# Router logits from the unnormed x2, the gate folded into the output weights, and the projection's blocks by halves

**Profiler page.** The page is one execution under the profiler, slowest core; times in us unless marked ns, Lnnn a source line. Parts: engine busy times, 40 slices in busy tenths (PEclk is TensorE's granted clock), DMA queues, the critical chain, the costliest instruction groups (busy, mean ns, idle before and its releaser), DMA issues.

```text
span 1158.4 us, 15405 instructions
## 1 busy us (share of the span) xinstructions
PE 995.8 (86%) x6060; PEld 506.9 (44%) x6060; DVE 451.9 (39%) x801; ACT 215.5 (19%) x410; POOL 124.4 (11%) x138
## 2 busy tenths in 40 slices
PE   4797999999999988899888999942699999999910
PEld 1585345555555444655456444421233333333300
DVE  5553110510104199958676222245022212222137
ACT  5300100011002320565464111110001000010011
POOL 1001000000000011200100122211000000000046
PEclk9898999999999999789899999975899999999965
DMA  9727740100101000007100010017977657647566
GB/s 386 275 81 221 190 145 8 55 30 27 54 1 55 0 2 3 2 1 301 63 1 1 10 45 36 37 55 285 377 282 298 241 194 300 235 173 306 211 222 249
DMA packets 47071, 158.11 MB, mean 136 GB/s; under 512 B 3178, under 2 KB 27770, under 8 KB 41507
## 3 DMA queue, kind: packets, MB, share of 16 engines
q1 hardware_dynamic: 32864, 98.09, 22.6%
q10 hardware_dynamic: 6628, 33.24, 7.5%
q0 software_dynamic: 7520, 25.95, 6.9%
HBM read 227.26 MB, written 21.23 MB: 215 GB/s over the span
## 4 chain that ended last, share of the span: by engine, by line
PE 80%; DVE 10%; DMA 3%; issue 3%; POOL 2%; ACT 2%; ACTq 0%; SPq 0%; DVEq 0%; POOLq 0%
PE psum L1404 17%; PE psum L1782 14%; PE psum L1701 10%; PE psum L1769 7%; PE psum L1400 7%; PE psum L1398 3%; PE psum L1616 2%; PE psum L1645 2%; PE psum L1757 2%; DMA region_d<-in_gate_up 2%; POOL region_a L521 2%; PE psum L1366 1%; PE psum L1658 1%; PE psum L1620 1%; ACT region_d L672 1%
## 5 line engine op out<-in xcount | busy, mean ns | idle before, releaser
L1404 PE MATMUL psum<-region_b,region_c 128*128 128x512 f32 x480 | 210.5, 597 | 0.0
L1404 PEld LDWEIGHTS psum<-region_b,region_c 128*128 128x128 f32 x480 | 90.7, 191 | 111.1 <-issue 110.4
L1782 PE MATMUL psum<-region_d,region_c 128*64 128x512 f32 x384 | 87.5, 609 | 8.8 <-DMA region_d<-in_gate_up 8.8
L1782 PE MATMUL psum<-region_a,region_c 128*64 128x512 f32 x384 | 86.8, 605 | 0.9 <-ACT region_c L740 0.9
L1701 PE MATMUL psum<-region_c,region_d 128*128 128x512 f32 x192 | 86.9, 596 | 0.0
L1400 PE MATMUL psum<-region_c,region_b 128*128 128x384 f32 (+1 forms) x256 | 83.6, 489 | 0.0
L1278 DVE TENSOR_TENSOR region_d<-region_d,psum 128x256 f32<-128x256 f32 x24 | 10.1, 421 | 164.4 <-ACT region_d L750 164.4
L1400 PEld LDWEIGHTS psum<-region_c,region_b 128*128 128x128 f32 x256 | 48.5, 190 | 34.2 <-issue 0.2
L1272 DVE TENSOR_TENSOR region_c<-psum,region_e 128x1024 f32<-128x1024 f32 x24 | 29.4, 1224 | 71.4 <-PE psum L1769 71.4
L750 ACT ACTIVATE region_d<-psum 128x256 f32<-128x256 f32 x24 | 9.2, 383 | 253.5 <-PE psum L1782 253.5
L1701 PEld LDWEIGHTS psum<-region_c,region_d 128*128 128x128 f32 x192 | 35.9, 190 | 43.7 <-issue 43.5
(11 more groups left out here) (339 smaller groups left out, 1254.5 us busy)
## 6 DMA issues: line engine op xcount, KB each, us to landing
region_a<-in_gate_up SPq DMA_DIRECT2D x24, 2048.0 KB
region_d<-in_gate_up SPq DMA_DIRECT2D x24, 2048.0 KB
region_a<-in_down ACTq DMA_DIRECT2D x24, 1024.0 KB
region_d<-in_down ACTq DMA_DIRECT2D x24, 1024.0 KB
region_d<-in_ada_w SPq DMA_DIRECT2D x16, 1024.0 KB, 7.1
y_d<-region_c ACTq DMA_DIRECT2D x24, 512.0 KB, 3.0
region_c<-in_w_in SPq DMA_DIRECT2D x6, 1536.0 KB, 7.2
region_d<-in_x SPq DMA_DIRECT2D x4, 1024.0 KB, 10.3
```

The costliest lines, as they stand in the source:

```text
L1404: mm = pe.matmul(bank(u % WIN_BANKS), ring[:, k, m * P:(m + 1) * P], hT[:, k, 512 * h:512 * h + 512], start=(k == 0), stop=(k == KD - 1))
L1782: mm = pe.matmul(bank(j % 2)[SUB * c:SUB * c + SUB], rowT[j % 2][:, k, SUB * c:SUB * c + SUB], wgu[2 * (j % 2) + c][:, k], start=(k == 0), ...
```

**Timings so far.**

| | us |
|---|---|
| median of 3 runs | 1157.66 |
| lowest, highest | 1148.7, 1159.64 |
| profiled execution, its own time | 1160.24 |
| its span in the trace | 1158.4 |
| TensorE busy (share of the span) | 995.8 (86%) |
| VectorE busy | 451.9 (39%) |
| ScalarE busy | 215.5 (19%) |
| GpSimd busy | 124.4 (11%) |

**Task.**

```python
mix = jnp.concatenate([o_fox, o_s5, o_hgrn], axis=-1) @ w_out[layer]
x = x + g_m * mix                                             # "x2" in the kernel
h = rms_norm(x, norm_ffn_w[layer]) * (1 + sc_f) + sh_f        # "h2"
x = x + g_f * moe_ffn(h, router_w, router_b, ...)
# inside moe_ffn:
logits = (t @ router_w + router_b).astype(F32)                # t = h by tokens; 16 experts
probs = jax.nn.softmax(logits, axis=-1)                       # then two experts of one group for each token
```

**Patch.** The output weights are now scaled by row and by gate in one operation on VectorE (`fold`). The addition to x2 reads the projection from PSUM, half a block at a time. TensorE transposes x2 itself; scale and norm weight are multiplied into the router weights, the shift's part of the logits comes from one product of ones with the shifted router weights (`bias_mm`), and the reciprocal root multiplies the finished logits. The normed block h2, which the experts read, is made beside this, for the last block after the logits' maxima are subtracted.

```diff
+            for v, src in ((a2c, mod_d[4]), (b2c, mod_d[3]), (nfc, A["norms"][1])):          # GpSimd
+                pool.dma_start(v, src.rearrange("(k p) -> p k", p=P), allow_slow_non_contiguous=True).then_inc(sem("cols2_in"), 16)
...
+            pool.tensor_tensor(shift_w, router_w, b3(b2c, NE), ALU.mult).then_inc(sem("route_w"), 1)
+            pool.tensor_tensor(a2c, a2c, nfc, ALU.mult).then_inc(sem("route_w"), 1)
...
+            pool.tensor_tensor(router_w, router_w, b3(a2c, NE), ALU.mult).then_inc(sem("route_w"), 1)
...
-                    last = act.activation(w_out[:, k], w_out[:, k], ACT.Copy, scale=wrow[:, k:k + 1])
...
             for i in range(NT):                                                                # ScalarE
-                act.wait_ge(sem("x2_ready"), i + 1)
+                act.wait_ge(sem("x2_ready"), 2 * i + 2)
                 act.activation(sq2, x2[:, i], ACT.Square, accum_out=ssq2[:, i:i + 1]).then_inc(sem("ssq2"), 1)
-                act.wait_ge(sem("h2_tr"), i + 1)
...
-                act.copy(h2T[i % 2][:, 0:4], bank(4).rearrange("p (k t) -> p k t", t=P)).then_inc(sem("h2T_act"), 1)
                 if i >= 1:
                     take_part2(i - 1)
+                if i < NT - 1:
+                    act.wait_ge(sem("x2_tr"), 2 * i + 1)
+                    act.copy(x2T[i % 2][:, 0:4], bank(4).rearrange("p (k t) -> p k t", t=P)).then_inc(sem("x2T_act"), 1)
...
+            def fold(k):                                                                       # VectorE
+                dve.scalar_tensor_tensor(out=w_out[:, k], in0=w_out[:, k], scalar=wrow[:, k:k + 1], in1=gmb, op0=ALU.mult, op1=ALU.mult).then_inc(sem("w_ready"), 1)
+
+            fold(0)
+            fold(1)
             fox_take(NT - 1)
+            for k in range(2, KD):
+                fold(k)
...
             def add_mix(i):
-                dve.tensor_tensor(mix_t[i % 2], bank(2 * (i % 2), 2), gmb, ALU.mult).then_inc(sem("mix_taken"), 1)
...
-                dve.tensor_tensor(x2[:, i], x2[:, i], mix_t[i % 2], ALU.add).then_inc(sem("x2_ready"), 1)
+                for n in range(2):
+                    dve.wait_ge(sem("mix_mm"), 2 * i + n + 1)
+                    v = x2[:, i, 512 * n:512 * n + 512]
+                    dve.tensor_tensor(v, bank(2 * (i % 2) + n), v, ALU.add).then_inc(sem("x2_ready"), 1)
...
+            add_mix(0)
+            fox_scale(1)
+            for i in range(NT - 1):
+                scale_h2(i)
+                add_mix(i + 1)
+                dve.wait_ge(sem("x2_tr"), 2 * i + 2)
...
+                dve.tensor_copy(x2T[i % 2][:, 4:8], bank(5).rearrange("p (k t) -> p k t", t=P)).then_inc(sem("x2T_dve"), 1)
...
+            for half in range(2):
+                dve.wait_ge(sem("x2_tr"), 2 * i + half + 1)
+                dve.tensor_copy(x2T[i % 2][:, 4 * half:4 * half + 4], bank(half).rearrange("p (k t) -> p k t", t=P)).then_inc(sem("x2T_dve"), 1)
...
+            link(dve.tensor_tensor(three(L), bank(7)[:, 256:256 + NT * NE].rearrange("p (i e) -> p i e", e=NE), b3(rstd2, NE), ALU.mult))
+            link(dve.tensor_tensor(three(L), three(L), route_b.unsqueeze(1).to_broadcast([P, NT, NE]), ALU.add))
             link(dve.tensor_reduce(mx[:, 0:NT], three(L), AX_X, ALU.max))
             dve.tensor_tensor(three(L), three(L), b3(mx[:, 0:NT], NE), ALU.subtract).then_inc(step("rt_sub"), 1)
+            scale_h2(NT - 1)
             dve.wait_ge(step("rt_exp"), nth("rt_exp"))
...
+            for k in range(KD):                                                                # TensorE, block 0
+                pe.wait_ge(sem("w_ready"), k + 1)
+                for n in range(2):
+                    mm = pe.matmul(bank(n), branch[k][:, 0:P], w_out[:, k, 512 * n:512 * n + 512], start=(k == 0), stop=(k == KD - 1))
...
+            def turn_x2(i):
+                for half in range(2):
+                    pe.wait_ge(sem("x2_ready"), 2 * i + half + 1)
...
+                    for k in range(4):
+                        mm = pe.transpose(bank(b)[:, k * P:(k + 1) * P], x2[:, i, (4 * half + k) * P:(4 * half + k + 1) * P], ident)
+                    mm.then_inc(sem("x2_tr"), 1)
...
             fox_sum(1)
-            for i in range(NT):
-                if i + 1 < NT:
-                    mix(i + 1)
-                if i >= 2:
-                    route_sum(i - 2)
-                turn_h2(i)
+            for i in range(NT - 1):
+                mix(i + 1, 0)
                 if i >= 1:
                     route(i - 1)
+                mix(i + 1, 1)
...
+                if i >= 1:
+                    route_sum(i - 1)
+                turn_x2(i)
+            turn_x2(NT - 1)
+            route(NT - 2)
             route_sum(NT - 2)
             route(NT - 1)
             route_sum(NT - 1)
```

More of the change, by code:

```diff
@@ L93 @@
 STEPS = {
-    "pe": "s5_W_tr s5_kern s5_U_tr s5_V_mm s5_y_mm s5_y_tr s5_glu_mm s5_o_tr f_tr count_mm list_mm".split(),
-    "act": "cact s5_dt s5_gate w_scaled rt_exp".split(),
-    "dve": "psum_zero norm_cols s5_ph s5_rot mod_cols s5_BA s5_CA kz_full s5_biased sssq s5_o cum_done efin rt_sub chosen expert_ready picks tok_set".split(),
+    "pe": "s5_W_tr s5_kern s5_U_tr s5_V_mm s5_y_mm s5_y_tr s5_glu_mm s5_o_tr f_tr bias_mm count_mm list_mm".split(),
+    "act": "cact s5_dt s5_gate rt_exp".split(),
+    "dve": "psum_zero norm_cols s5_ph s5_rot mod_cols s5_BA s5_CA kz_full s5_biased sssq s5_o cum_done efin bias_read rt_sub chosen expert_ready picks tok_set".split(),
     "pool": "mhalf_set rstd_x srstd a2_mul a2_ready".split(),
@@ L299, in hybrid_trunk_layer @@
         gmb, b2b, a2b, nfw = cut(rd, 10240, D), cut(rd, 11264, D), cut(rd, 13440, D), cut(re_, 5168, D)
-        mix_t = [cut(ra, D * i, D) for i in range(2)]
         h2 = [cut(ra, 2048 + D * i, D) for i in range(2)]
-        h2T = [cut(ra, 4096 + D * i, KD, P) for i in range(2)]
+        x2T = [cut(ra, 4096 + D * i, KD, P) for i in range(2)]
         sq2 = cut(ra, 8192, D)
@@ L305, in hybrid_trunk_layer @@
         ssq2, rstd2, ssq3, rstd3 = little(NT), little(NT), little(NT), little(NT)
+        a2c, b2c, nfc, route_b = [cut(re_, 6320 + KD * i, KD) for i in range(3)] + [cut(re_, 6344, NE)]
+        shift_w = cut(re_, 6368, KD, NE)
         branch = [cFox[:, 0], cFox[:, 1], cFox[:, 2], cS5[:, 0], cS5[:, 1], cHg[:, 0], cHg[:, 1], cHg[:, 2]]
@@ L487, in _ @@
             pool.tensor_tensor(a2b, a2b, nfw, ALU.add).then_inc(step("a2_ready"), 1)
+            for v, src in ((a2c, mod_d[4]), (b2c, mod_d[3]), (nfc, A["norms"][1])):
+                pool.dma_start(v, src.rearrange("(k p) -> p k", p=P), allow_slow_non_contiguous=True).then_inc(sem("cols2_in"), 16)
+            pool.wait_ge(sem("cols2_in"), 48)
+            pool.wait_ge(sem("late_in"), 16)
+            pool.tensor_tensor(shift_w, router_w, b3(b2c, NE), ALU.mult).then_inc(sem("route_w"), 1)
+            pool.tensor_tensor(a2c, a2c, nfc, ALU.mult).then_inc(sem("route_w"), 1)
+            pool.wait_ge(sem("route_w"), 2)
+            pool.tensor_tensor(a2c, a2c, nfc, ALU.add).then_inc(sem("route_w"), 1)
+            pool.wait_ge(sem("route_w"), 3)
+            pool.tensor_tensor(router_w, router_w, b3(a2c, NE), ALU.mult).then_inc(sem("route_w"), 1)
             def power(ss, r, n):
@@ L504, in _ @@
             pool.wait_ge(sem("h2_out1"), 16 * NT // 2)
-            pool.wait_ge(sem("mix_mm"), NT)
+            pool.wait_ge(sem("mix_mm"), 2 * NT)
             for t in range(TILES):
@@ L700, in _ @@
                     fox_power(0)
[L701 to L705, removed]
-                    last = act.activation(w_out[:, k], w_out[:, k], ACT.Copy, scale=wrow[:, k:k + 1])
-                    if k == KD - 1:
-                        last.then_inc(step("w_scaled"), 1)
             square_fox(NT - 1)
@@ L717, in take_part2 @@
                     act.wait_ge(sem("route_mm"), i - 1)
-                act.copy(parts[i % 2], bank(6 + i % 2)[:, 0:P]).then_inc(sem("route_sb"), 1)
+                act.copy(parts[i % 2], bank(6)[:, 0:P]).then_inc(sem("route_sb"), 1)
             for i in range(NT):
@@ L722, in _ @@
                     act.wait_ge(sem("ssq2"), i)
-                act.wait_ge(sem("x2_ready"), i + 1)
+                act.wait_ge(sem("x2_ready"), 2 * i + 2)
                 act.activation(sq2, x2[:, i], ACT.Square, accum_out=ssq2[:, i:i + 1]).then_inc(sem("ssq2"), 1)
-                act.wait_ge(sem("h2_tr"), i + 1)
-                if i >= 2:
-                    act.wait_ge(sem("route_part"), i - 1)
-                act.copy(h2T[i % 2][:, 0:4], bank(4).rearrange("p (k t) -> p k t", t=P)).then_inc(sem("h2T_act"), 1)
                 if i >= 1:
                     take_part2(i - 1)
+                if i < NT - 1:
+                    act.wait_ge(sem("x2_tr"), 2 * i + 1)
+                    act.copy(x2T[i % 2][:, 0:4], bank(4).rearrange("p (k t) -> p k t", t=P)).then_inc(sem("x2T_act"), 1)
             take_part2(NT - 1)
@@ L1128, in _, with scale_h2 @@
                     fox_scale(0)
```

(102 more changed lines are left out.)

**Predicted.** The prediction took TensorE as the limit in the output projection, with the gain in the tail behind it. It summed 1157.66 - 8.3 + 1.2 - 1.1 = about 1149.5 us, range 1142 to 1157.

**After the run.** New time over old: 0.9957, so close to no change.

| us | before | after |
|---|---|---|
| median | 1157.74 (20 runs) | 1152.11 (20 runs) |
| lowest, highest | 1148.7, 1161.73 | 1146.3, 1155.73 |
| profiled execution, own time | 1160.24 | 1153.29 |
| its span | 1158.4 | 1151.5 |

The ratio after/before is 0.9957, 95% interval 0.9941 to 0.9972: about 5.0 us less (0.0043 x 1157.7), between 3.2 and 6.8.

A forecast was written before the change was run, and what follows sets the result against it.

The forecast's parts named there:

- 13.60 becomes about 5.3: 8.3 saved.: Tail from last projection product to first router operation on VectorE: taking the norm out cuts 13.60 us to about 5.3.
- The 2.1 us for the transposes and eviction of the last block but one, with hand-overs: In the tail: block 6's transposes (1.07) hide the last half-addition, its eviction (0.68) follows; about 2.1 us with hand-overs, estimated.
- The last two router products and sums: End of the tail: the two router products and sums take what they took before, 771.21 - 768.02 = 3.19 us.
- ScalarE's weight scaling leaves attention: 1.1 saved.: In attention: one of the scaling's eight pieces, 1.13 us, is on the chain, so removing it saves 1.1 us.
- The eight folds: VectorE, projection weights: about 1.28 us each, two before the first product; a weight block is consumed in 1.74, so they keep ahead.
- The counter-case: Folds hold up the first block and the last attention eviction, in full 8 x 1.28 = 10.2 us, giving 1159.7 us.
- Nothing lost or won in the seven blocks of the middle.: Output projection: product count stays and the new order's extra waits fall inside the next block's products, so nothing is expected.
- Given back: ... together some 1.2.: Router: last scaling (1.28) between maxima and softmax sums, plus one dependent small operation, together cost some 1.2 us.

**Why the prediction was right on the end and the range, and which steps missed.**

The prediction was 1149.5 us, 8.2 under before; measured were 1152.11, and 5.0 less by the ratio. The main cause is the one it named: the norm no longer stands between the projection and the router. The tail from the last projection product to the first router operation fell from 13.60 to 4.69 us. With the router's part alone (gate, row scaling and additions as before) it was 6.47, and the expert numbers, counted from the same point in attention, were written 3.13 us earlier; with the folded gate and the half additions alone it was 12.85, and they came 1.79 earlier; with both, 5.99.

- *"13.60 becomes about 5.3: 8.3 saved."* Right in its cause, and measured 8.91; the terms are in part luck. The 2.1 us for the transposes and eviction of the last block but one, with hand-overs, came out as 1.93, but of other pieces: the last block's own eight transposes, for which there was no term, follow the others at once (sixteen took 1.79 in the chain), and the eviction ran beside them. The last two router products and sums, said to take 3.19 as before, took 2.76; there TensorE's clock shows. In the kernel before, TensorE waited 6.06 us for GpSimd inside the tail, and behind that wait eight transposes took 1.97 us and sixteen router products 1.08 (start us, duration us, engine, line, operation):

```profile
766.05 1.97 PE L1711 MATMUL psum<-cst,region_a 128*128 128x128 f32 x8 [6.06 <-POOL region_a L499]
...
767.95 1.08 PE L1721 MATMUL psum<-region_a,small 128*32 128x128 f32 x16
```

After, sixteen transposes took 1.95 and the router products 0.65:

```profile
757.52 1.95 PE L1737 MATMUL psum<-cst,region_b 128*128 128x128 f32 x16
...
759.42 0.65 PE L1747 MATMUL psum<-region_a,small 128*32 128x128 f32 x16
```

The mean granted clock of the tail before is 0.75 of full speed, that is, in part at the lower of the two levels, 1.2 instead of 2.4 GHz; after, it is 1.00. The views of busy time in a stretch (us PE, PEld, DVE, ACT, POOL busy, granted clock, DMA share, GB/s), first before:

```profile
757.61:771.21 13.60, 6.34 (x71) 4.60 (x71) 5.03 (x6) 3.12 (x7) 4.17 (x5) 0.75 0.26 87
```

and after:

```profile
757.54:762.23 4.69, 3.89 (x55) 3.06 (x53) 2.58 (x5) 2.17 (x5) 0.74 (x2) 1.00 0.01 2
```

- *"ScalarE's weight scaling leaves attention: 1.1 saved."* Right: 1.04 in the whole change, and 1.03 or 1.04 in every kernel without that scaling.
- *The eight folds (the scalings of the output weights by row and gate, now on VectorE) keep ahead of TensorE.* Right: the first block took 13.93 us as before. The counter-case, 10.2 us of folds in TensorE's way, did not come.
- *Nothing lost or won in the seven blocks of the middle.* Wrong by 1.16 us. The new waits cost nothing there, as forecast, but TensorE's new order does, and that was put at nothing without a reason. It takes the router products of block 5 (0.57), the product for the shift (0.22) and one more router sum (0.13) ahead of the last projection product; the remaining 0.24 lies between the products. Before, the router products and the sum ran free of charge while TensorE waited for the norm. The stretch from first to last product grew from 122.46 to 123.62, and only in kernels with the new router.
- *"Given back: ... together some 1.2."* This is the step that failed most: 2.80 were given back between the first router operation and the expert numbers. The last scaling and the added operation cost 1.01 of them, 0.76 the scaling (measured by moving it ahead of the logits). The other 1.79 are GpSimd, for which the prediction had no term: its 2.34 us addition of the shift, which had ended before the router's operations, now runs beside them, and a VectorE multiplication with both operands in SBUF is held until it ends, 2.10 us instead of 0.29. With that addition cut to 64 columns the multiplication took 0.29 again and the stretch was 1.79 us shorter; with the scaling moved ahead of the logits the hold moved to the addition of the router's bias, which took 2.06 us instead of 0.29, and the multiplication took 0.29.

Sum of the measured terms: -1.04 + 1.16 - 8.91 + 2.80 = -5.99 in the traces, inside the interval of the ratio (3.2 to 6.8). Against the forecast of 8.2, the two misses cost 1.16 and 1.6, and the tail gave 0.6 more. The range of 1142 to 1157 reached to within 0.7 us of the time before, so that the time fell inside it says little about these steps.

The price could have been read before. In the timeline of the kernel before, two GpSimd operations of 1024 columns in attention, a multiplication and an addition, each ran beside a VectorE operation of 640 columns that takes 0.55 when alone:

```profile
551.13 2.74 DVE L1092 TENSOR_SCALAR region_d<-region_d,small 128x640 f32<-128x640 f32 x1
...
551.18 2.35 POOL L485 TENSOR_TENSOR region_d<-region_d,region_e 128x1024 f32<-128x1024 f32 x1 [21.62 <-DMA region_e<-in_norms]
...
553.61 2.48 POOL L487 TENSOR_TENSOR region_d<-region_d,region_e 128x1024 f32<-128x1024 f32 x1
...
553.98 2.45 DVE L1092 TENSOR_SCALAR region_d<-region_d,small 128x640 f32<-128x640 f32 x1
...
560.46 0.55 DVE L1092 TENSOR_SCALAR region_d<-region_d,small 128x640 f32<-128x640 f32 x1
```

The operations of 640 columns are of another form, one tensor and one number for each row, and no run took GpSimd's operations away from them, so that they are held by GpSimd is read from these rows and not tested. In the first pair the two started within 0.05 us of each other. With the folded gate and the half additions alone the same pair went the other way: VectorE's operation took 0.55 us and GpSimd's 2.71.

For two tensors in SBUF, as in the held softmax multiplication, the Trainium skill, on the page "SBUF — State Buffer", section "SBUF: two separate sides", says that VectorE and GpSimd share one pair of SBUF ports under an exclusive lock: a VectorE operation with two SBUF inputs and a GpSimd operation that reads SBUF do not run together, and the later one waits for the whole of the earlier. The traces agree: the multiplication took 2.10 us beside a 2.34 us addition and 0.29 without it, and one with an operand from PSUM took 0.29 beside an addition of the same length.

What stays open: the difference between the 5.99 us of the traces and the 5.0 of the ratio is within the run-to-run scatter and was not resolved. What decides a pair that starts within 0.05 us is not known either.

**What to carry to other kernels.**

Where a stage's end is a chain of small steps on several engines, look for a step that can be pulled behind the product it feeds (a norm's factor on the finished logits), and price the whole tail from the last big product to the first consumer. Then ask what the step that was moved off the chain now runs beside: here GpSimd's last addition took 2.35 us of the chain while VectorE waited, and off the chain it still cost 1.79, because VectorE then worked on SBUF operands beside it. Small work that TensorE did while waiting is free only as long as it stays behind the last big product.

**What was not expected of the hardware.**

- A 2.34 us addition on GpSimd stretched a VectorE multiplication of two SBUF operands from 0.29 to 2.10 us, yet a reduction (0.28) and a reciprocal (0.20) at its start, and a multiplication with one operand in PSUM (0.29), kept their times. The held operation shows as busy, not as waiting. It goes the other way too: a GpSimd operation on a single column took 0.19 us in the kernel before, and 0.78 in all five other kernels, where it started 1.02 or 1.03 us into a VectorE multiplication of two SBUF operands that takes 1.76.
- An earlier x2 was worth 1.78 us where the router didn't need the norm and only 0.75 where it did, because there the square stood in ScalarE's queue behind two evictions (0.59 and 0.27) of earlier blocks and began 1.13 us after x2 was ready.
